# Three moves around an MoE router: a bias sum on TensorE, the last tile's expert rows on GpSimd, the choice split four and one

### What does this kernel compute?

```python
z  = ALPHA * x + gate * (mixed @ w_out)        # y: the output projection
x  = layer_norm(z, g, b)
h  = x * (1 + scale) + shift                   # latent and context tokens have their own scale and shift
lg = h @ [w_group | w_expert]                  # 4 + 32 columns
# top-1 group, top-2 experts in it; weight = p_group * softmax over the two logits
out = sum over the two experts of weight * (silu(h @ w_gate) * (h @ w_up)) @ w_down
x  = layer_norm(ALPHA * x + gate2 * out, g2, b2)
```

### What does the change do?

The tile-3 router product moves between the two halves of the last y tile, and the expert choice is made for tiles 0 to 3 there and for tile 4 alone at the end. The two VectorE reductions over the eight blocks of the folded router weights go; the bias product sums the blocks itself, with one matmul of 72 columns for each block and sum, 16 in place of one of 144 columns. The expert rows of tile 4 are computed by GpSimd, not by VectorE, as soon as that tile is normalised.

```diff
-IN_LAST_TILE = [("hT", 3), ("lg", 2)]
+IN_LAST_TILE = [("hT", 3), ("lg", 2), ("lg", 3)]
...
-        FOLDED = z(15040, 144).rearrange("p (i g n) -> p i g n", i=2, g=2)
...
                 for t in range(NT):                          # GpSimd
+                    if t == 4:
+                        pool.wait_ge(ln_normed, 10 * l + 5)
+                        pool.wait_ge(d_hst[0], 16 * (3 * l + 2))
+                        chain(nc.gpsimd.tensor_tensor(HB[:, 0, :], X[:, 4, :], R4[:, 1, :], ALU.mult))
+                        nc.gpsimd.tensor_tensor(HB[:, 0, :], HB[:, 0, :], R3[:, 1, :], ALU.add).then_inc(h_ready, 1)
+
                     pool.wait_ge(h_ready, 5 * l + t + 1)
                     pool.dma_start(HD[t * 128:(t + 1) * 128, :], HB[:, t % 2, :]).then_inc(d_hst[t % 2], 16)
...
-                    dve.wait_ge(wr_folded, 6 * l + 4)
-                    for i, src in enumerate((WBX, WRX)):
-                        V.tensor_reduce(FOLDED[:, i, :, :], src.rearrange("p g k n -> p g n k"), AX.X, ALU.add).then_inc(wr_folded, 1)
...
                                 logits(2)
-                                choose(0, 3)
+                                logits(3)
+                                choose(0, 4)
...
-                logits(3)
                 logits(4)
-                choose(3, 2)
+                choose(4, 1)
...
                 V.tensor_tensor(ex, m2, m1, ALU.subtract).then_inc(rt_exp_in, 1)
-                expert_rows(4)
...
                     elif kind == "bias":
-                        pe.wait_ge(wr_folded, 6 * (l + 1))
+                        pe.wait_ge(wr_folded, 4 * (l + 1))
                         open_group(pe, "bias", l, t)
-                        ins = T.matmul(ps("bias", l, t)[:, 0:144], const("ones")[:, 0:128], FOLDED.rearrange("p i g n -> p (i g n)"),
-                                       start=True, stop=True)
+                        for i, folded in enumerate((WBX, WRX)):
+                            for k in range(KD):
+                                ins = T.matmul(ps("bias", l, t)[:, 72 * i:72 * i + 72].rearrange("p (g n) -> p g n", g=2), const("ones")[:, 0:128],
+                                               folded[:, :, k, :], start=(k == 0), stop=(k == KD - 1))
                         close_group(ins, "bias", l, t)
```

### What did one profiled run look like?

How to read it: one execution, slowest core, us unless ns; L and a number is a source line. 1 busy time by engine, 2 the same in 40 slices (tenths; PEclk the granted TensorE clock), 3 DMA queues, 4 the chain that set the end, 5 groups by cost and what they waited for, 6 DMA issues and landing times.

```text
span 1378.1 us, 17093 instructions
## 1 busy us (share of the span) xinstructions
PE 1180.0 (86%) x6569; PEld 677.5 (49%) x6569; DVE 589.4 (43%) x1171; ACT 344.1 (25%) x687; POOL 187.4 (14%) x177
## 2 busy tenths in 40 slices
PE   4999999999999998985976757999999967977754
PEld 2554455555446774553643423555554545544432
DVE  2122332300355666754412115079986662412117
ACT  1334454411244433120211106110032111211112
POOL 1000000010000010311351112500001302432110
PEclk9999999999999999995999978999999977999987
DMA  9423566935010136035999946211104056999763
GB/s 346 176 75 123 203 218 246 326 114 185 6 66 10 68 117 248 31 121 221 378 409 407 379 162 257 68 59 59 61 34 168 31 192 253 410 410 407 295 249 149
DMA packets 98368, 266.59 MB, mean 193 GB/s; under 512 B 12571, under 2 KB 14882, under 8 KB 97138
## 3 DMA queue, kind: packets, MB, share of 16 engines
q1 hardware_dynamic: 81888, 228.26, 43.8%
q0 software_dynamic: 16080, 37.14, 7.3%
q10 hardware_dynamic: 322, 0.12, 0.0%
HBM read 257.65 MB, written 28.79 MB: 208 GB/s over the span
## 4 chain that ended last, share of the span: by engine, by line
PE 66%; SPq 11%; DMA 9%; DVE 7%; issue 3%; ACT 3%; ACTq 0%; POOLq 0%; DVEq 0%; POOL 0%
PE ps L2123 18%; PE ps L2134 15%; PE ps L2577 4%; SPq L662 4%; SPq L661 4%; SPq L660 4%; DMA weights<-in_moe_w_up 3%; PE ps L2042 3%; PE ps L2259 3%; PE ps L2421 2%; PE ps L2594 2%; PE ps L2402 2%; PE ps L2226 1%; DMA mix_cm<-in_moe_w_up 1%; PE ps L2094 1%
## 5 line engine op out<-in xcount | busy, mean ns | idle before, releaser
L2123 PE MATMUL ps<-h_cm,weights 128*128 128x512 f32 (+1 forms) x896 | 246.0, 437 | 1.1 <-ACT h_cm L985 1.1
L2123 PEld LDWEIGHTS ps<-h_cm,weights 128*128 128x128 f32 x896 | 136.8, 192 | 114.1 <-issue 113.7
L2134 PE MATMUL ps<-weights,mix_cm 128*128 128x512 f32 x288 | 126.2, 595 | 1.0 <-ACT mix_cm L1171 1.0
L2577 PE MATMUL ps<-weights,scratch 128*64 128x256 f32 x704 | 98.8, 443 | 32.4 <-DMA weights<-in_moe_w_up 29.4
L1660 DVE SCALAR_TENSOR_TENSOR scratch<-scratch,taps_cm 128x655 f32<-128x655 f32 x120 | 101.5, 897 | 2.5 <-ACT scratch L1242 1.0
L2577 PEld LDWEIGHTS ps<-weights,scratch 128*64 128x64 f32 x704 | 63.1, 161 | 72.7 <-issue 35.4
L1946 DVE TENSOR_TENSOR scratch<-ps,scratch 128x128 f32<-128x128 f32 x38 | 11.1, 292 | 180.9 <-ACT scratch L1280 180.8
L2134 PEld LDWEIGHTS ps<-weights,mix_cm 128*128 128x128 f32 x288 | 54.0, 190 | 64.8 <-issue 64.7
L2134 PE MATMUL ps<-weights,h_cm 128*128 128x512 f32 (+1 forms) x240 | 82.6, 504 | 3.1 <-DMA weights<-in_ab_w_in 3.1
L2134 PEld LDWEIGHTS ps<-weights,h_cm 128*128 128x128 f32 x240 | 42.1, 193 | 43.3 <-issue 40.0
L844 POOL DMA_INDIRECT expert_rows<-scratch,gather_scatter_rows x32 | 32.9, 1029 | 193.2 <-ACT scratch L1286 91.0
(11 more groups left out here) (411 smaller groups left out, 1852.3 us busy)
## 6 DMA issues: line engine op xcount, KB each, us to landing
weights<-in_mod_w SPq DMA_DIRECT2D x13, 2048.0 KB, 8.6
weights<-in_moe_w_gate SPq DMA_DIRECT2D x44, 512.0 KB, 9.2
weights<-in_moe_w_up SPq DMA_DIRECT2D x44, 512.0 KB, 12.4
weights<-in_moe_w_down SPq DMA_DIRECT2D x44, 512.0 KB, 13.9
x_tm<-in_mod_w SPq DMA_DIRECT2D x10, 2048.0 KB, 8.7
weights<-in_ab_w_in SPq DMA_DIRECT2D x6, 2048.0 KB, 12.4
weights<-in_cd_w_in SPq DMA_DIRECT2D x5, 2048.0 KB, 18.7
h_cm<-in_moe_w_gate SPq DMA_DIRECT2D x16, 512.0 KB, 11.2
```

The lines of the kernel that those rows point to most:

```text
L2123: ins = T.matmul(ps(*name)[:, a:b], w[:, k, col:col + 128], HT[:, k, a:b], start=(k == 0), stop=(k == KD - 1))
L2134: ins = T.matmul(ps(*name)[:, at:at + w.shape[2]], src[:, k, t * 128:t * 128 + 128], w[:, k, :], start=(k == 0), stop=(k == KD - 1))
L2577: ins = T.matmul(pair_bank(u)[SL * i:SL * i + SL, 0:256].rearrange("p (g f) -> p g f", g=2), XGT[:, u % 2, at:at + SL], w[:, k, :, :], sta ...
```

### What were the times without the change?

| what | value |
|---|---|
| median of 3 runs | 1374.37 us (1372.31 to 1379.95) |
| the profiled execution's own time | 1379.95 us |
| its span | 1378.1 us |
| mean granted TensorE clock | 0.940 of full speed |
| TensorE matmul busy | 1180.0 us, 86% of the span |
| VectorE busy | 589.4 us, 43% |
| GpSimd busy | 187.4 us, 14% |
| chain that ended last | TensorE 66%, SyncE's issue queue 11%, DMA 9%, VectorE 7% |

### What happened to the run time?

Slower: a run takes 0.68% more time than it did.

With the change the kernel takes 1388.05 us (13 runs, 1382.0 to 1395.64) against 1378.19 us for the kernel before in the same sitting (13 runs, 1372.31 to 1382.77): ratio 1.0068, 95% interval 1.0047 to 1.0091. By this ratio it is 9.4 us slower (6.5 to 12.5).

A forecast was written before the change was run, and what follows sets the result against it. The prediction took an unbroken chain of waits, TensorE then VectorE, from output projection to gather as the bound; 3.2 + 1.1 - 0.4 + 2 = +5.9 us a layer, 11.8 in all, gave 1386 us, range 1379 to 1391.

The forecast's parts named there:

- +3.2 us a layer: Bias product on TensorE: 32 instructions in about 3.4 us instead of 2 in 0.24 us, on the chain of waits.
- hold up the choice by 3.5 us: Expert choice for tile 4 on VectorE: its operations wait for GpSimd's two new passes of some 2.4 us each.
- 1.5 gained: Tile 4's expert rows: two passes of about 1.23 us leave VectorE's chain; the counting product then ends about 1 us of that.
- each delay here reaches the end in full: Output projection to expert gather: every delay counts fully, once per layer, as later expert weights load after the first pair's result.
- the +2 of the rows: Tile 4's expert rows moved to GpSimd: 3.5 us delay of the choice against 1.5 gained, net +2 a layer.
- +1.1 us for the tile-3 router product: Last y tile: its 1.71 us come before the second half, and TensorE waits for VectorE's gating with only half its transposes.
- -0.4 for choosing one tile at the end: Expert choice after the last tile: choosing for one tile, not two, gives back about 0.4 us a layer.

### Why was the prediction right in direction and size, and where it missed?

The forecast was 11.8 us more than the kernel before (1386 us), the measurement 9.4 us more (ratio 1.0068, interval 1.0047 to 1.0091; 1388.05 us against 1378.19 in one sitting). That the absolute times, 1386 and 1388, lie closer than the differences is luck: the kernel before was 3.8 us slower in that sitting than in the runs that the forecast started from.

**Main cause: the bias product.** Summing the eight blocks on TensorE took 32 instructions where one product had taken 2, and 3.52 us where that had taken 0.24, in a stretch in which the chain of waits never leaves TensorE. The forecast was +3.2 us a layer; the traces show +3.28 in both layers. Put alone into the kernel before, it made the time 1.0047 times as long (1.0026 to 1.0068), 6.5 us, which is twice 3.28. With the bias sum as before and the rest as changed, the ratio was 1.0031 (1.0009 to 1.0052). The two VectorE reductions that it replaced took 2.25 us of VectorE, off the chain of waits; with them back the piece took its old 31.36 us. The forecast read the price from a neighbour of another width: 16 instructions of 36 columns in 1.71 us are 0.107 us each, and 32 of 72 columns in 3.52 us are 0.110 each. At these widths the number of instructions set the time, not the columns. The Trainium skill (TensorE: Matmul & The Clock Gate, LDWEIGHTS) puts the loading of the stationary operand at its columns divided by 1.2, in ns; an estimate from it for 128 columns is 107 ns. The spacing in both rows is close to that, but a single load of these products is recorded with 0.19 us, overlapping the next, so the trace does not show that the loads set the pace.

**The expert rows on GpSimd: right up to the gather, missed behind it.** The forecast was that GpSimd's passes would hold up the choice by 3.5 us, against 1.5 gained, net +2. With the rows put back on VectorE, the choice and the counting behind it took 13.07 us; with them on GpSimd 15.05 and 15.21: +1.98 and +2.14. The wait sits in two operations, 1.73 and 2.16 us long in layer 0, which take 0.26 and 0.16 without GpSimd, a loss of 3.5 us. Each ends within 0.05 us of the end of a GpSimd pass, and with GpSimd's passes cut in half there were three long operations of 0.92 to 1.13 us in one layer and four of 0.80 to 1.13 in the other, where there had been two. The Trainium skill (SBUF — State Buffer, Who interferes with whom) says that a VectorE instruction with two SBUF inputs contends with a GpSimd instruction that reads SBUF, and that the one that comes second is blocked entirely; the rows agree, with 0.16 us for a one-input reduction and 0.25 us for an operation fed from PSUM, both under a GpSimd pass.

The step that failed is "each delay here reaches the end in full": the forecast let the +2 of the rows pass the first gather unchanged. The rows were ready earlier relative to the gather, 16.7 us ahead of it instead of 11.7, and the last weight transfers start when the rows are ready. So the first gather no longer shared the DMA engines with them (84 GB/s in its stretch instead of 309) and took 3.34 and 3.46 us instead of 4.48 and 4.66. That gives back 1.14 and 1.20 us, more than half of the +2. In all eight traces the gather took 3.32 to 3.46 us with the rows on GpSimd and 4.42 to 5.29 with them on VectorE. Placed alone in the kernel before, the rows on GpSimd changed the time by a factor of 0.9999 (0.9976 to 1.0022). How much is lost depends on timing as well: in that kernel the choice and counting grew by 2.11 us in layer 0, but by 0.54 in layer 1, where the choice met only one of the two passes.

**The last tile: right mechanism, size off with the clock.** The forecast was +1.1 us for the tile-3 router product ahead of the last half of y, and -0.4 for choosing one tile at the end. The product costs 1.80 us there (layer 1, at full clock). From the end of y to the end of the last router product the chain is 0.77 and 1.56 us shorter. That makes +1.03 and +0.24, and the choice gave back 0.44 (13.51 us before, 13.07 with one tile at the end and the expert rows on VectorE). The spread is that of the last router product, which took 2.52 and 3.16 us before at a granted clock of 0.75 and 0.59, and 2.14 and 1.99 with the change at 0.89 and 1.00. Not foreseen was that in layer 0 the granted clock fell to 1.2 GHz behind the two router products in a row, so that the last half of y took 8.66 us instead of 6.95. With the choice three and two and the product behind y again, the rest as changed, the kernel took 1.0062 times the time of before (1.0038 to 1.0086), too close to 1.0068 to show what the split is worth.

**The sum.** To the first gather the two traces show +7.56 and +5.22 us, 12.8 in all, and to the end of the first expert pair +4.92 and +3.65, 8.6 in all, where 11.8 was forecast and 9.4 (6.5 to 12.5) measured. The clock has its part in these sums, 1.7 us lost in the last y tile of layer 0, some 1.5 gained in the two last router products and 1.9 in the two first pairs, so 8.6 and 9.4 lying together is partly luck. What stays open: the changed kernel with the rows back on VectorE took 1391.97 us, ratio 1.012 (1.0078 to 1.0162) in four runs, higher than the changed kernel, while its trace, that of its fastest run, shows a stretch 0.3 to 0.5 us shorter. The two slowest of the four had a mean granted clock of 0.935 and 0.938, the fastest 0.943; a lower clock went with a longer time in the other kernels too (with the rows alone on GpSimd 1371.03 us at 0.943 and 1386.35 at 0.936), so the four may have drawn low. The runs with the rows alone speak against a benefit of that size.

### What carries over to other kernels?

Small float32 products, each with its own load of 128 columns, were priced here by their number and not by their width: 16 products of 72 columns in place of one of 144 cost 3.3 us on an engine that sets the pace, to save 2.25 us on one that does not. Before work is moved from VectorE to GpSimd, look at what VectorE does in the same microseconds: where it runs a chain of short operations with two SBUF inputs, one of them may wait out each GpSimd pass. And follow a moved piece to what it releases: here an earlier signal started the weight transfers earlier and cleared the way for the next gather, which paid for more than half of the wait.

### What did the runs show of the hardware?

A four-column VectorE operation that takes 0.16 us alone took 2.16 us beside a GpSimd pass of 2.33 us: the wait is set by the other engine's pass, not by the operation's own size. It goes both ways: in the kernel before, a VectorE pass of 1024 columns that had waited behind one GpSimd pass (2.46 us instead of 1.22) ran on into the next, which took 3.23 us instead of 2.36. The last weights of the expert stage, where they were still landing, made the first gather a third to a half longer (4.42 to 5.29 us instead of 3.32 to 3.46). And in layer 0 of three of the four kernels with the two router products in a row ahead of the last half of y, TensorE's granted clock fell to 1.2 GHz for the start of that half (8.30 to 8.66 us instead of 6.95); the fourth such kernel and layer 1 of all four kept 2.4 GHz. The runs do not say what decides it.
